# Two more places for streamed weight chunks, and both chunks of the last gate loaded at the end of the mixing stage, in an eight-core layer kernel

## The chip, the cores and the metric

The kernel runs on all 8 cores of one Trainium2 chip; each core computes one block of 128 tokens of a sequence of 1024. The metric is the device time of the slowest core in microseconds (us), median over runs.

## The reference, cut to what matters

```python
h = rms_norm(x, norm_mix_g)
q, k, v, z, xbc, dt_raw, g_att, g_ssm = split(h @ w_in)
o_att = window_attention(q, k, v, ...) @ w_o_attn
o_ssm = ssd_mixer(z, xbc, dt_raw, ...) @ w_o_ssm
mixed = sigmoid(g_att) * o_att + sigmoid(g_ssm) * o_ssm
x = x + mixed @ w_out
x = x + peer(rms_norm(x, norm_ffn_g), w_peer_q, sub_keys, peer_u, peer_v)
ple_gate = sigmoid(rms_norm(x, norm_ple_g) @ w_ple_gate)
x = x + (p @ w_ple) * ple_gate
```

`peer` picks, for every token and each of 8 heads, 16 of 16384 experts by two short key searches, fetches the u and v rows of each (1024 numbers apiece), and adds up gelu(u . h) * gate * v: 128 expert rows per token.

## The kernel before, in words

Everything is float32. The program has three stages, each written as one function per engine, and the engines meet through semaphores.

- The **prefix stage** (`prefix_stage`, to about 333 us) projects all 1024 tokens onto the state-space inputs and runs the scan, ending with four additions `states_added` (L841).
- The **mixing stage** (`mix_stage`, to about 468 us) makes 18 outputs of the core's own 128 tokens on TensorE (`output(o)`), from weight chunks of 128 x 4096 numbers (2 MB) that pass through on-chip memory: chunk 0 for keys and values, 1 and 2 queries, 3 to 6 z, 7 to 10 the gates of the branches, 11 to 14 the state-space output, 15 and 16 the attention output, 17 and 18 the output projection. Where more precision is wanted (`SPLITS`), ScalarE first copies the rounded part of a chunk (L1290) and VectorE makes the rest (L1453); then each block takes three multiplications (L1096 to L1098).
- The **expert stage** (`peer_stage`) uses chunks 19 to 22 (`QUERY_CHUNK` = 19, two heads in each: `queries(head)`, L1714) for the queries, and chunks 23 and 24 (`GATE_CHUNK` = 23) for the last gate. Its main loop goes over 128 slots, in rounds of four and at the end of one. For each slot GpSimd gathers 128 rows of 8 KB (u and v of one expert per token, L1650) into one of 8 row slots (`RING`); VectorE takes the dot product (L1966); ScalarE writes a diagonal matrix of weights (L1836); TensorE adds the v rows with it (L1756, two multiplications a slot). A gather into a used row slot waits until the slot's old rows were both dotted and multiplied (L1669, L1670). At rounds 22 to 29 ScalarE and VectorE split the gate chunks (L1848, L1997).

The chunks are loaded by SyncE, one after the other in the order 0 to 24, by `Stream.load` (L136); SyncE also issues small loads between them. There are 4 places: chunk c lies in place (c + 2) % 4, so its load waits until chunk c - 4 was last used (`wait_used`). Chunks 0 to 3 are loaded in the prefix stage, 4 to 22 in `mix_stage.sync`, 23 and 24 in `peer_stage.sync`, where they wait for the queries of heads 1 and 3:

```python
for c in (GATE_CHUNK, GATE_CHUNK + 1):
    sp.wait_ge(queried, 2 * (c - stream.PLACES - QUERY_CHUNK) + 2)
    stream.load(sp, a["w_stream"], c)
```

Ahead of chunk 19, SyncE waits for output 11 (`made(BY_ACT - 1)`) and loads the core's own tokens `x_own` (0.5 MB) and the embedding weights `w_ple` (1 MB, into the place of `halo_h`). After chunk 10 it loads 1.7 MB of inputs of the expert stage (`experts.load`). On TensorE the order around the stages' border is: outputs 12 to 17, with `sum_up(3)` of the attention behind output 12, the transposes of x1, `first_queries` (head 0, L1686), `scores(0)`, `queries(1)`, `scores(1)`, `begin_sum`, then round 0, ahead of which come the queries of head 2. Head h from 2 on is asked for in round 4(h - 2), so chunk 22 is first used in round 16.

Of the kernel before, what the change touches and what calls it, by code (L numbers as in the profile page):

```python
# [29 lines left out]
P = 128  # L30
# [79 lines left out]
class Stream:  # L110
# [5 lines left out]
    PLACES = 4  # L116

    def __init__(self, nc, ctx):

        with nc.sbuf_tensor("split_input", [P, 2, KD, T], F32R) as split_input:  # L120
            self.split_input = split_input[:]
            self.rounded = split_input[:].rearrange("p s (r k) (t n) -> p (s r) (k t) n", r=self.PLACES // 2, n=HALF)
        self.places = ctx.enter_context(nc.sbuf_tensor("stream", [P, self.PLACES, KD, HALF], F32))[:]
        self.arrived = [ctx.enter_context(nc.semaphore(f"stream_arrived{r}")) for r in range(self.PLACES)]

    def place(self, c):

        return self.places[:, (c + self.PLACES // 2) % self.PLACES, :, :]

    def rest(self, c):  # L130

        return self.rounded[:, (c + self.PLACES // 2) % self.PLACES, :, :]

    def load(self, engine, weights, c):

        engine.dma_start(flat(self.place(c)), weights[c * P:(c + 1) * P, :]).then_inc(self.arrived[c % self.PLACES], 16)  # L136

    def wait(self, engine, c):
        engine.wait_ge(self.arrived[c % self.PLACES], 16 * (c // self.PLACES + 1))
# [774 lines left out]
class ExpertInputs:  # L914
# [13 lines left out]
    def load(self, engine, a):  # L928
# [5 lines left out]
        self.all = 16 * (len(loads) + 1)  # L934

    def load_embedding(self, engine, a):
# [3 lines left out]
def mix_stage(nc, program, a, const, stream, banks, experts, halo_h, rstd_col, y, bias, x1, mixed, x_t, product, states_added,  # L940
# [8 lines left out]
    with ExitStack() as memory:  # L949
# [21 lines left out]

        with nc.sbuf_tensor("mix_early_high", [P, KD, HALF], F32R) as early_place:
# [4 lines left out]
        prob = sb("prob", [P, 2, 4, 2 * P])  # L977
        top, neg_top, sink_gap, sink_exp, denom, inverse = (
            sb(what, [P, 2, 4]) for what in ("top", "neg_top", "sink_gap", "sink_exp", "denom", "inverse"))
        gates = sb("gates", [P, 2, D])  # L980
        y_mean, y_root, y_aux = (sb(what, [P, GROUPS]) for what in ("y_mean", "y_root", "y_aux"))
# [5 lines left out]
        with nc.sbuf_tensor("mix_own_parts", [P, 2, KD, P], F32R) as own_place:  # L987
# [3 lines left out]

        s_acc = ps("s_acc", [P, 4, 2 * P])
# [4 lines left out]
        (high_made, rest_made, first_used, high_kept, own_high, own_split, x_own_in, small_in, act_taken, dve_taken, qk_squared,  # L997
         qk_inverted, qk_rooted, qk_normed, turned, turn_kept, scores_made, scaled, topped, exped, probs_ready, probs_turned,
         probs_kept, summed_up, drained, zeroed, gated, y_squared, y_averaged, y_logged, gates_open, y_rooted, y_normed, mixed_ready, x1_made,
         chain) = (  # L1000
            sem(s) for s in (
                "high_made", "rest_made", "first_used", "high_kept", "own_high", "own_split", "x_own_in", "small_in", "act_taken",
                "dve_taken", "qk_squared", "qk_inverted", "qk_rooted", "qk_normed", "turned", "turn_kept", "scores_made",
                "scaled", "topped", "exped", "probs_ready", "probs_turned", "probs_kept", "summed_up", "drained", "zeroed",
# [40 lines left out]
        def sync(sp):  # L1045
            for c in range(stream.PLACES, GATE_CHUNK):
                wait_used(sp, c - stream.PLACES)
                if c == QUERY_CHUNK:

                    sp.wait_ge(product, made(BY_ACT - 1))  # L1050
                    sp.dma_start(x_own[:], a["x_own"]).then_inc(x_own_in, 16)
                    experts.load_embedding(sp, a)
                stream.load(sp, a["w_stream"], c)
                if c == stream.PLACES:
                    sp.wait_ge(states_added, GROUPS)
# [172 lines left out]
        def take(act, o):  # L1228
# [14 lines left out]
            else:  # L1243
                branch_of, half = divmod(o - 8, 2)
                act.activation(gates[:, branch_of, half * HALF:(half + 1) * HALF], source,
                               ACT.Sigmoid if o == BY_ACT - 1 else ACT.Copy, scale=own).then_inc(act_taken, 1)

        def scalar(act):
# [46 lines left out]
            def exps(s):  # L1295
                b = s % 2
                act.wait_ge(topped, s + 1)
                if s == 0:
                    act.wait_ge(zeroed, 1)
# [26 lines left out]
            def open_gates():  # L1326
                act.wait_ge(act_taken, BY_ACT - 1)
                act.activation(gates[:, 0, :], gates[:, 0, :], ACT.Sigmoid).then_inc(gates_open, 1)
                act.activation(gates[:, 1, 0:HALF], gates[:, 1, 0:HALF], ACT.Sigmoid).then_inc(gates_open, 1)
# [50 lines left out]
        def vector(dve):  # L1380
# [96 lines left out]
            def take(o):  # L1477
# [4 lines left out]
                if kind == "os":  # L1482
                    dve.wait_ge(gates_open, 1)
                    dve.tensor_tensor(branch[:, part], banks[:, o % 2, :], gates[:, 0, part], ALU.mult).then_inc(dve_taken, 1)
                elif kind == "oa":
                    dve.wait_ge(gates_open, 2)
                    dve.wait_ge(act_taken, BY_ACT)
                    link(dve.tensor_tensor(mixed[:, part], banks[:, o % 2, :], gates[:, 1, part], ALU.mult))
                    dve.sem_inc(dve_taken, 1)
                    dve.tensor_tensor(mixed[:, part], mixed[:, part], branch[:, part], ALU.add).then_inc(mixed_ready, 1)  # L1490
                else:
                    dve.wait_ge(x_own_in, 16)
                    dve.tensor_tensor(x1[:, part], banks[:, o % 2, :], x_own[:, part], ALU.add).then_inc(x1_made, 1)

            dve.memset(prob[:, :, :, 0:HALO], 0.0).then_inc(zeroed, 1)
# [65 lines left out]
def peer_stage(nc, program, a, const, stream, gate_acc, experts, x1, x_t, x_parts, x2, out_dram, stored, x_t_kept, x1_made):  # L1561

    name = "peer"
    with ExitStack() as memory:
# [25 lines left out]
        rows = sb("rows", [P, RING, 2 * D])  # L1590
        h = sb("h", [P, D])
        mean, inverse, root, aux = (sb(what, [P, 2]) for what in ("mean", "inverse", "root", "aux"))
        query = sb("query", [P, 2, 2, P])
        score = sb("score", [P, PEER_HEADS, 2, KEYS])
        best = sb("best", [P, 2, TOP])
# [52 lines left out]
        def gpsimd(pool):  # L1648
# [11 lines left out]
            for slot in range(SLOTS):  # L1660
# [126 lines left out]
        def scalar(act):  # L1787
# [4 lines left out]
            for half in two:  # L1792
                act.wait_ge(x1_made, half + 1)
                square_half(ple, x1, half, x1_squares).then_inc(x1_squared, 1)
# [23 lines left out]
            for n, slots in enumerate(ROUNDS):  # L1818
                first, end = slots[0], slots[-1] + 1
                if first == 2 * TOP:  # L1820
                    act.wait_ge(ple_made, 1)
                    act.activation(ple[:], flat(gate_acc[:, :, :]), ACT.Copy).then_inc(ple_kept, 1)
# [236 lines left out]
def build_layer(nc, a, out):  # L2059
    rel_row = nc.dram_tensor("scratch_rel_row", (Q_HEADS, ROW_COLS), F32, kind="Internal").ap()  # L2060
    sums = nc.dram_tensor("scratch_sums", (SSM_HEADS, P), F32, kind="Internal").ap()
    with ExitStack() as ctx:
# [11 lines left out]
        with nc.sbuf_tensor("x_parts", [P, 2, KD, P], F32R) as x_parts_place:  # L2074
            x_parts = x_parts_place[:]
# [130 lines left out]
```

## Time and profile before

| | us |
|---|---|
| median of 3 runs (917.74 to 921.8) | 919.91 |
| the profiled execution, its own time | 915.94 |
| its span, slowest core (core 5) | 914.4 |
| spans of the 8 cores | 906.0 to 914.4 |
| TensorE busy on core 5 | 771.9 |
| VectorE / ScalarE / GpSimd busy | 570.6 / 293.0 / 182.5 |
| read from HBM by core 5 | 211.69 MB |

The profile shows one execution on its slowest core. "Busy" of an engine is the time with an instruction in flight; the DMA share is the mean over the core's 16 DMA engines of the time in which a packet is under way. Queue q1 carries what SyncE issues, q0 what GpSimd issues. A start time of a DMA instruction on SyncE is when it is issued, not when its data land.

### The profile page before, as it was taken

Reading aid. Unit: us, or ns where it says so; the run is one execution under the profiler, and the core shown is the slowest. Engines: PE = TensorE matmul, PEld = TensorE weight load, DVE = VectorE, ACT = ScalarE, POOL = GpSimd, SP = SyncE. Lnnn points to the kernel's source line nnn. Section 1 sums busy time; section 2 is a strip of 40 time slices with the busy share of each in tenths; the row PEclk is TensorE's granted clock in tenths of the full one; section 3 lists DMA queues with packets and bytes.
Section 4 is the critical chain, followed back from the end, with each engine's and each line's share of the span. In section 5 each row is a group of like instructions: output and inputs, shape, how many; then the busy total and the mean of one; then the engine's idle time right before and its main releaser. Section 6 shows DMA issues by size and latency. Waiting matters only on the chain.

```text
span 914.4 us, 10159 instructions; the slowest of 8 cores (906.0 to 914.4 us)
## 1 busy us (share of the span) xinstructions
PE 771.9 (84%) x3078; PEld 507.5 (55%) x3078; DVE 570.6 (62%) x1016; ACT 293.0 (32%) x536; POOL 182.5 (20%) x176
## 2 busy tenths in 40 slices
PE   7999999999999999999981585787768778766877
PEld 6678888888888757657770242243424234222325
DVE  5577686685766637688956554565655465575553
ACT  7244331321313137677612121021212021222423
POOL 0307000000000000000011441443334423343330
PEclk8999999999999999999995998897988979798799
DMA  8603320111100679988999999999999999999991
GB/s 246 179 24 101 132 68 25 53 41 47 47 1 1 188 246 323 316 292 283 325 343 342 312 341 335 326 335 326 342 332 335 340 326 328 341 330 316 330 341 58
DMA packets 31702, 212.93 MB, mean 233 GB/s; under 512 B 4528, under 2 KB 6160, under 8 KB 12064
## 3 DMA queue, kind: packets, MB, share of 16 engines
q0 software_dynamic: 20096, 138.04, 45.5%
q1 hardware_dynamic: 11408, 74.23, 24.9%
q8 instruction: 26, 0.43, 0.2%
q14 instruction: 28, 0.23, 0.1%
q10 hardware_dynamic: 144, 0.00, 0.0%
HBM read 211.69 MB, written 0.57 MB: 232 GB/s over the span
## 4 chain that ended last, share of the span: by engine, by line
PE 49%; DMA 28%; DVE 9%; issue 7%; ACT 4%; POOL 2%; DVEq 0%; POOLq 0%; ACTq 0%; SPq 0%
DMA peer_rows<-in_peer_uv,peer_expert 22%; PE prefix_odd_banks L369 12%; PE banks L369 11%; PE peer_expert_acc L1756 8%; DMA stream<-in_w_stream 3%; DVE peer_rows L1966 3%; PE prefix_sums L525 3%; POOL peer_rows L1650 2%; PE banks L1077 2%; PE prefix_turn L487 2%; PE banks L1096 2%; PE banks L1097 2%; PE banks L1098 2%; DMA peer_rows<-in_peer_uv,peer_expert_half 2%; PE banks L400 2%
## 5 line engine op out<-in xcount | busy, mean ns | idle before, releaser
L1756 PE MATMUL peer_expert_acc<-peer_rows,peer_diagonal 128*128 128x512 f32 x508 | 269.1, 689 | 123.3 <-ACT peer_diagonal L1836 123.1
L1756 PEld LDWEIGHTS peer_expert_acc<-peer_rows,peer_diagonal 128*128 128x128 f32 x508 | 109.4, 222 | 275.7 <-issue 275.7
L1650 POOL DMA_INDIRECT peer_rows<-in_peer_uv,peer_expert x126 | 146.8, 1165 | 547.4 <-DVE peer_expert L1906 292.3
L1966 DVE SCALAR_TENSOR_TENSOR peer_rows<-peer_rows,peer_h 128x1024 f32<-128x1024 f32 x128 | 154.9, 1225 | 126.0 <-DMA peer_rows<-in_peer_uv,peer_expert 123.7
L1831 ACT ACTIVATE peer_hidden<-peer_hidden 128x4 f32<-128x4 f32 (+1 forms) x41 | 8.4, 205 | 301.4 <-DVE peer_rows L1966 301.4
L369 PE MATMUL banks<-split_input,prefix_w_hi 128*128 128x512 f32 x320 | 89.9, 402 | 3.4 <-ACT split_input L597 2.2
L369 PE MATMUL prefix_odd_banks<-split_input,prefix_w_hi 128*128 128x512 f32 x320 | 90.3, 404 | 0.0
L756 DVE SCALAR_TENSOR_TENSOR prefix_conv<-prefix_padded,prefix_taps,prefix_conv 128x1024 f32<-128x1024 f32 x60 | 77.1, 1285 | 6.3
L369 PEld LDWEIGHTS banks<-split_input,prefix_w_hi 128*128 128x128 f32 x320 | 59.7, 190 | 18.7 <-issue 5.3
L369 PEld LDWEIGHTS prefix_odd_banks<-split_input,prefix_w_hi 128*128 128x128 f32 x320 | 60.2, 190 | 15.8 <-issue 2.0
L369 PE MATMUL banks<-split_input,prefix_w_lo 128*128 128x512 f32 x160 | 50.7, 398 | 0.0
L369 PE MATMUL prefix_odd_banks<-split_input,prefix_w_lo 128*128 128x512 f32 x160 | 50.6, 398 | 0.0
L1836 ACT ACTIVATE peer_diagonal<-const_identity,peer_active 128x128 f32<-128x128 f32 x127 | 41.5, 391 | 18.7 <-DVE peer_active L1972 18.0
L586 ACT ACTIVATE prefix_w_hi<-prefix_w_raw 128x1024 fp32r<-128x1024 f32 x20 | 21.2, 1058 | 71.6 <-PE prefix_odd_banks L369 40.6
L624 ACT ACTIVATE prefix_conv<-prefix_conv 128x1024 f32<-128x1024 f32 x16 | 17.0, 1061 | 67.7 <-DVE prefix_conv L756 67.6
L1453 DVE TENSOR_TENSOR split_input<-stream,mix_high 128x2048 fp32r<-128x2048 f32 x16 | 36.1, 2286 | 3.4 <-ACT mix_high L1290 3.4
L1077 PE MATMUL banks<-stream,halo_h 128*128 128x512 f32 x80 | 35.7, 595 | 0.0
L369 PEld LDWEIGHTS banks<-split_input,prefix_w_lo 128*128 128x128 f32 x160 | 30.3, 190 | 7.4
L369 PEld LDWEIGHTS prefix_odd_banks<-split_input,prefix_w_lo 128*128 128x128 f32 x160 | 30.3, 190 | 7.4
L1290 ACT ACTIVATE mix_high<-stream 128x2048 fp32r<-128x2048 f32 x16 | 29.8, 1911 | 12.0 <-PE banks L1098 9.6
L737 DVE TENSOR_TENSOR prefix_padded<-prefix_odd_banks,prefix_rstd 128x1024 f32<-128x1024 f32 x10 | 12.2, 1224 | 31.0 <-PE prefix_odd_banks L369 30.9
L703 DVE TENSOR_TENSOR prefix_w_lo<-prefix_w_raw,prefix_w_hi 128x1024 fp32r<-128x1024 f32 x20 | 24.9, 1246 | 4.9 <-DVE prefix_conv L756 2.9
(362 smaller groups left out, 1054.8 us busy)
## 6 DMA issues: line engine op xcount, KB each, us to landing
stream<-in_w_stream SPq DMA_DIRECT2D x25, 2048.0 KB, 13.0
prefix_w_raw<-in_w_xbc SPq DMA_DIRECT2D x24, 512.0 KB, 4.0
prefix_staging<-in_x_t SPq DMA_DIRECT2D x8, 512.0 KB, 5.6
prefix_square<-scratch_sums POOLq DMA_DIRECT2D x4, 512.0 KB, 5.0
peer_rows<-in_peer_uv,peer_expert POOLq DMA_INDIRECT x126, 11.3
halo_h<-in_x_t SPq DMA_DIRECT2D x1, 1024.0 KB, 8.8
bias<-scratch_rel_row POOLq DMA_DIRECT2D x1, 1024.0 KB, 7.7
experts_keys<-in_peer_keys SPq DMA_DIRECT2D x1, 1024.0 KB, 13.0
```

What stands on the lines that cost most here:

```text
L369: mm = pe.matmul(bank(n)[:, half * HALF:(half + 1) * HALF], w[:, order(n) % 2, k * P:(k + 1) * P], h[:, k, half * HALF:(half + 1) * HALF], ...
L525: pe.matmul(sums[:, slot, :], b_nat[:, c, g, :], x_scaled[:, j % 2, c, :], start=(c == 0), stop=(c == OWN - 1))
L586: act.activation(w_hi[:, order(n) % 2, :], w_raw[:, n % RAW, :], ACT.Copy).then_inc(high, 1)
L703: dve.tensor_tensor(w_lo[:, order(n) % 2, :], w_raw[:, n % RAW, :], w_hi[:, order(n) % 2, :].bitcast(F32), ALU.subtract).then_inc(low, 1)
L756: ins = dve.scalar_tensor_tensor(out=out, in0=source[:, k:k + count], scalar=tap[:, k:k + 1], in1=out, op0=ALU.mult, op1=ALU.add)
L1077: mm = pe.matmul(banks[:, o % 2, :], halo_h[:, k, P:], stream.columns(c, k), start=(k == 0), stop=(k == KD - 1))
L1290: act.activation(high_part(c, half), stream.place(c)[:, HALVES[half], :], ACT.Copy).then_inc(high_made, 1)
L1453: dve.tensor_tensor(stream.rest(c)[:, half, :], stream.place(c)[:, half, :], high_part(c, i).bitcast(F32), ALU.subtract).then_inc(rest_mad ...
L1650: pool.indirect_dma_start(rows[:, slot % RING, :], None, a["peer_uv"], bass.IndirectOffsetOnAxis(ap=expert[:, slot:slot + 1], axis=0)).the ...
L1756: mm = pe.matmul(expert_acc[:, half, :], diagonal[:, slot % DIAGONALS, :], rows[:, slot % RING, D + half * HALF:D + (half + 1) * HALF], st ...
L1836: act.activation(diagonal[:, slot % DIAGONALS, :], const.identity, ACT.Copy, scale=active[:, slot:slot + 1]).then_inc(diagonal_made, 1)
L1966: dve.scalar_tensor_tensor(out=u, in0=u, scalar=1.0, in1=h[:], op0=ALU.mult, op1=ALU.mult, accum_out=hidden[:, slot:slot + 1]).then_inc(do ...
```

## The change

Six places take the part of four. Chunks 0 to 18 go round five places, the fifth in memory that the prefix stage had used before (so its first load waits for `states_added`); it lasts into the expert stage. Chunk 19 goes to a sixth, which lies over row slots 4 and 5 of the gathers, and is the only one there; chunk 20 goes to the fifth, 21 to 24 to the other four. So a load waits for the chunk that last had its place: for chunks 5 to 18 that is c - 5, for 20 to 24 it is c - 6 (14 to 18). The gate chunks are loaded by `mix_stage.sync`. Chunk 19 waits for `summed_up` (the end of the attention) in place of a used chunk; `x_own` and `w_ple` are still loaded ahead of it. The gather into row slot 4 waits for the queries of head 1.

Besides, tiles share memory: one half of `gates` lies in `x_t`, `ple` lies in `w_ple`, `gated` in the stack of the stages, and the memory kept for GpSimd's DMA descriptors (`dynamic_dma_scratch_size`) is given as 8192 bytes a partition, where nothing was given before. `x_own` now counts on the semaphore `experts.arrived`, so VectorE's `take(16)` and `take(17)` wait for all of the expert inputs. The memset of `prob` is waited for by VectorE itself, no longer by ScalarE.

```diff
@@ -113,7 +113,9 @@
-    PLACES = 4
+    PLACES, FIFTH, SIXTH = 4, 4, 5
...
+    PLACE_OF = (4 * (2, 3, 0, 1, FIFTH))[:19] + (SIXTH, FIFTH, 2, 3, 0, 1)
@@ -121,22 +123,29 @@
-        self.arrived = [ctx.enter_context(nc.semaphore(f"stream_arrived{r}")) for r in range(self.PLACES)]
+        self.arrived = [ctx.enter_context(nc.semaphore(f"stream_arrived{r}")) for r in range(self.PLACES + 2)]
+        self.fifth = self.fifth_rest = self.sixth = None
...
+    def occupants(self, c):
...
+        return [b for b in range(c) if self.PLACE_OF[b] == self.PLACE_OF[c]]
...
-        return self.places[:, (c + self.PLACES // 2) % self.PLACES, :, :]
+        if self.PLACE_OF[c] == self.SIXTH:
+            return self.sixth
+        return self.fifth if self.PLACE_OF[c] == self.FIFTH else self.places[:, self.PLACE_OF[c], :, :]
...
-        return self.rounded[:, (c + self.PLACES // 2) % self.PLACES, :, :]
+        return self.fifth_rest if self.PLACE_OF[c] == self.FIFTH else self.rounded[:, self.PLACE_OF[c], :, :]
...
-        engine.dma_start(flat(self.place(c)), weights[c * P:(c + 1) * P, :]).then_inc(self.arrived[c % self.PLACES], 16)
+        engine.dma_start(flat(self.place(c)), weights[c * P:(c + 1) * P, :]).then_inc(self.arrived[self.PLACE_OF[c]], 16)
...
-        engine.wait_ge(self.arrived[c % self.PLACES], 16 * (c // self.PLACES + 1))
+        engine.wait_ge(self.arrived[self.PLACE_OF[c]], 16 * (len(self.occupants(c)) + 1))
@@ -931,9 +940,10 @@
-        self.all = 16 * (len(loads) + 1)
...
-    def load_embedding(self, engine, a):
+        self.all = 16 * (len(loads) + 2)
...
+    def load_last(self, engine, a, x_own):
+        engine.dma_start(x_own[:], a["x_own"]).then_inc(self.arrived, 16)
@@ -969,16 +979,18 @@
+        prob = sb("prob", [P, 2, 4, 2 * P])
...
-        prob = sb("prob", [P, 2, 4, 2 * P])
...
-        gates = sb("gates", [P, 2, D])
-        y_mean, y_root, y_aux = (sb(what, [P, GROUPS]) for what in ("y_mean", "y_root", "y_aux"))
+        gates = (flat(x_t[:, :, :]), sb("gates", [P, D]))
+        y_norm = sb("y_norm", [P, 3, GROUPS])
+        y_mean, y_root, y_aux = (y_norm[:, n, :] for n in range(3))
@@ -989,19 +1001,23 @@
+        with nc.sbuf_tensor("mix_fifth_rest", [P, KD, HALF], F32R) as fifth_rest:
+            stream.fifth_rest = fifth_rest[:]
+        stream.fifth = sb("fifth", [P, KD, HALF])
@@ -1043,16 +1059,19 @@
-            for c in range(stream.PLACES, GATE_CHUNK):
-                wait_used(sp, c - stream.PLACES)
+            for c in range(stream.PLACES, GATE_CHUNK + 2):
+                if stream.occupants(c):
+                    wait_used(sp, stream.occupants(c)[-1])
+                if c == stream.PLACES:
+                    sp.wait_ge(states_added, GROUPS)
...
-                    sp.dma_start(x_own[:], a["x_own"]).then_inc(x_own_in, 16)
-                    experts.load_embedding(sp, a)
+                    experts.load_last(sp, a, x_own)
...
+                    sp.wait_ge(summed_up, KV_HEADS)
...
-                    sp.wait_ge(states_added, GROUPS)
@@ -1295,8 +1314,6 @@
-                if s == 0:
-                    act.wait_ge(zeroed, 1)
@@ -1481,18 +1498,18 @@
-                    dve.tensor_tensor(branch[:, part], banks[:, o % 2, :], gates[:, 0, part], ALU.mult).then_inc(dve_taken, 1)
+                    dve.tensor_tensor(branch[:, part], banks[:, o % 2, :], gates[0][:, part], ALU.mult).then_inc(dve_taken, 1)
...
-                    link(dve.tensor_tensor(mixed[:, part], banks[:, o % 2, :], gates[:, 1, part], ALU.mult))
+                    link(dve.tensor_tensor(mixed[:, part], banks[:, o % 2, :], gates[1][:, part], ALU.mult))
...
-                    dve.wait_ge(x_own_in, 16)
+                    dve.wait_ge(experts.arrived, experts.all)
...
-            dve.memset(prob[:, :, :, 0:HALO], 0.0).then_inc(zeroed, 1)
+            link(dve.memset(prob[:, :, :, 0:HALO], 0.0))
@@ -1588,10 +1605,14 @@
+        OF_QUERIES = range(4, 6)
+        stream.sixth = flat(rows[:, OF_QUERIES[0]:OF_QUERIES[-1] + 1, :]).rearrange("p (k n) -> p k n", n=HALF)
...
+        x1_squares, x2_squares = sb("x1_squares", [P, 2]), sb("x2_squares", [P, 2])
@@ -1606,13 +1627,11 @@
-        x1_squares, x2_squares = sb("x1_squares", [P, 2]), sb("x2_squares", [P, 2])
-        ple = sb("ple", [P, D])
...
-        gate_high = (stream.rest(GATE_CHUNK - 1), stream.rest(GATE_CHUNK + 2))
...
-        gated = sb("gated", [P, D])
+        gate_high = (stream.rest(QUERY_CHUNK + 1), stream.rest(QUERY_CHUNK + 2))
...
+        ple = flat(experts.w_ple[:, 0:2, :])
@@ -1635,10 +1654,6 @@
-            for c in (GATE_CHUNK, GATE_CHUNK + 1):
...
-                sp.wait_ge(queried, 2 * (c - stream.PLACES - QUERY_CHUNK) + 2)
-                stream.load(sp, a["w_stream"], c)
@@ -1664,6 +1679,9 @@
+                if slot == OF_QUERIES[0]:
...
+                    pool.wait_ge(queried, 2)
@@ -2071,8 +2089,8 @@
-        with nc.sbuf_tensor("x_parts", [P, 2, KD, P], F32R) as x_parts_place:
-            x_parts = x_parts_place[:]
+        with nc.sbuf_tensor("x_parts", [P, 2, KD, P], F32R) as x_parts_place, nc.sbuf_tensor("gated", [P, D], F32) as gated_place:
+            x_parts, gated = x_parts_place[:], gated_place[:]
@@ -2187,7 +2205,7 @@
-    nc = bass.Bass("TRN2", target_bir_lowering=False)
+    nc = bass.Bass("TRN2", target_bir_lowering=False, dynamic_dma_scratch_size=8192)
```

The change in SyncE's order, from the last chunks of the mixing stage on. Before (`stream` is the four places, `in_w_stream` the weights):

```order
L136 DMA stream<-in_w_stream 128x4096 [waits mix_first_used]
L136 DMA stream<-in_w_stream 128x4096 [waits mix_product]
L1051 DMA mix_x_own<-in_x_own 128x1024 [waits mix_product]
L937 DMA halo_h<-in_w_ple 128x2048
L136 DMA stream<-in_w_stream 128x4096
L136 DMA stream<-in_w_stream 128x4096 [waits mix_product] x3
L136 DMA stream<-in_w_stream 128x4096 [waits peer_queried] x2
L1645 DMA out<-peer_gated 128x512 [waits peer_finished]
```

Now (`mix_fifth` is the fifth place, `peer_rows` here the sixth):

```order
L145 DMA stream<-in_w_stream 128x4096 [waits mix_product]
L145 DMA stream<-in_w_stream 128x4096 [waits mix_first_used]
L946 DMA mix_x_own<-in_x_own 128x1024 [waits mix_product]
L947 DMA halo_h<-in_w_ple 128x2048
L145 DMA peer_rows<-in_w_stream 128x4096 [waits mix_summed_up]
L145 DMA mix_fifth<-in_w_stream 128x4096 [waits mix_product]
L145 DMA stream<-in_w_stream 128x4096 [waits mix_product] x4
L1660 DMA out<-gated 128x512 [waits peer_finished]
```

The two loads that waited for `peer_queried` now wait for outputs of the mixing stage, as the loads ahead of them do, and chunk 18 (the last ahead of `x_own`) waits for the first half of output 13 instead of its end.

GpSimd's order at the start of the gathers, now (before, the six gathers from slot 2 on stood in one row without a wait):

```order
L1665 DMA peer_rows<-in_peer_uv,peer_expert 128x2048 [waits peer_routed] x2
L1665 DMA peer_rows<-in_peer_uv,peer_expert 128x2048 x2
L1665 DMA peer_rows<-in_peer_uv,peer_expert 128x2048 [waits peer_queried]
L1665 DMA peer_rows<-in_peer_uv,peer_expert 128x2048 x3
L1665 DMA peer_rows<-in_peer_uv,peer_expert 128x2048 [waits peer_routed,peer_dotted,peer_multiplied]
```

The fifth gather has a wait of its own; nothing else of GpSimd's moved.

## Rows read from the trace of the kernel before

**Rows 1.** The page: GB/s of all DMA in 40 equal slices of the span.
```profile
GB/s 246 179 24 101 132 68 25 53 41 47 47 1 1 188 246 323 316 292 283 325 343 342 312 341 335 326 335 326 342 332 335 340 326 328 341 330 316 330 341 58
```

**Rows 2.** Windows: us, busy (count) of PE, PEld, DVE, ACT, POOL; clock, DMA share, GB/s.
```profile
337.00:338.00 1.00, 1.00 (x3) 0.38 (x2) 0.82 (x1) 1.00 (x2) 0.00 (x0) 1.00 0.49 180
...
338.00:409.00 71.00, 71.00 (x294) 44.88 (x292) 52.78 (x77) 51.10 (x92) 0.00 (x0) 1.00 0.97 318
409.00:412.00 3.00, 2.46 (x19) 1.63 (x19) 2.79 (x10) 2.97 (x5) 0.00 (x0) 1.00 0.14 49
...
434.00:476.00 42.00, 38.00 (x204) 30.91 (x202) 30.00 (x53) 18.32 (x21) 1.31 (x2) 1.00 1.00 333
...
570.00:700.00 130.00, 98.83 (x238) 45.74 (x238) 75.54 (x193) 27.29 (x73) 47.46 (x41) 0.85 1.00 333
```

**Rows 3.** Groups of instructions of core 5, 488 to 880 us: busy, mean ns, idle before.
```profile
L1756 PE MATMUL peer_expert_acc<-peer_rows,peer_diagonal 128*128 128x512 f32 x486 | 258.5, 693 | 118.7 <-ACT peer_diagonal L1836 118.7
L1966 DVE SCALAR_TENSOR_TENSOR peer_rows<-peer_rows,peer_h 128x1024 f32<-128x1024 f32 x123 | 148.8, 1225 | 122.3 <-DMA peer_rows<-in_peer_uv,peer_expert 120.1 <-DVE peer_place L1886 1.2 <-DVE peer_index L1886 1.0
```

**Rows 4.** SyncE's loads, in order of time: start, duration; chunk 4, then 16 to 24.
```profile
335.30 0.33 SPq L136 DMA_DIRECT2D stream<-in_w_stream  x1
...
424.66 0.33 SPq L136 DMA_DIRECT2D stream<-in_w_stream  x1
...
431.43 0.33 SPq L136 DMA_DIRECT2D stream<-in_w_stream  x1
...
436.97 0.33 SPq L136 DMA_DIRECT2D stream<-in_w_stream  x1
...
442.58 0.33 SPq L1051 DMA_DIRECT2D mix_x_own<-in_x_own  x1
...
448.74 0.33 SPq L136 DMA_DIRECT2D stream<-in_w_stream  x1
...
459.69 0.33 SPq L136 DMA_DIRECT2D stream<-in_w_stream  x1
...
462.92 0.33 SPq L136 DMA_DIRECT2D stream<-in_w_stream  x1
...
472.88 0.33 SPq L136 DMA_DIRECT2D stream<-in_w_stream  x1
...
548.81 0.33 SPq L136 DMA_DIRECT2D stream<-in_w_stream  x1
```

**Rows 5.** DMA queues and issues of core 5, 545 to 565 us (last column: us to landing).
```profile
q1 hardware_dynamic: 144, 2.10, 26.6%
...
peer_rows<-in_peer_uv,peer_expert POOLq DMA_INDIRECT x6, 18.6
```

**Rows 6.** The same view, 570 to 875 us.
```profile
peer_rows<-in_peer_uv,peer_expert POOLq DMA_INDIRECT x98, 10.7
```

**Rows 7.** Instructions in order of time at the waits that the change adds or moves.
```profile
332.82 0.69 DVE L841 TENSOR_TENSOR y<-y,prefix_from_state 128x512 f32<-128x512 f32 x1 [0.26 <-DVE prefix_from_state L835]
...
337.18 1.23 DVE L1458 TENSOR_TENSOR mix_own_parts<-halo_h,mix_own_parts 128x1024 fp32r<-128x1024 f32 x1 [3.12 <-ACT mix_own_parts L1293]
...
424.51 1.09 PE L1166 MATMUL mix_o_acc<-mix_prob_t,mix_v 128*64 128x256 f32 x8
...
459.79 0.69 DVE L1493 TENSOR_TENSOR y<-banks,mix_x_own 128x512 f32<-128x512 f32 x1 [3.31 <-PE banks L1098]
...
469.06 3.74 PE L1714 MATMUL peer_query_acc<-x_t,stream 128*128 128x128 f32 x32
...
479.38 0.93 POOL L1650 DMA_INDIRECT peer_rows<-in_peer_uv,peer_expert  x1 [0.27 <-issue]
```

**Rows 8.** GpSimd's gathers: durations min/median/max in ns, first and last start.
```profile
L1650 POOL DMA_INDIRECT peer_rows<-in_peer_uv,peer_expert x126: 932/938/1980, 473.0 to 873.9; - x126
L1655 POOL DMA_INDIRECT peer_rows<-in_peer_uv,peer_expert_half x4: 938/965/1923, 875.7 to 879.9; - x4
```

**Rows 9.** Who waited for whom, core 5, 488 to 880 us: total, times, longest.
```profile
POOL peer_rows L1650 <- issue: 19.4, 41, 2.7
```

More of the change, by code:

```diff
@@ L995, in mix_stage @@
         turn = ps("turn", [P, 4, P])
-        (high_made, rest_made, first_used, high_kept, own_high, own_split, x_own_in, small_in, act_taken, dve_taken, qk_squared,
+        (high_made, rest_made, first_used, high_kept, own_high, own_split, small_in, act_taken, dve_taken, qk_squared,
          qk_inverted, qk_rooted, qk_normed, turned, turn_kept, scores_made, scaled, topped, exped, probs_ready, probs_turned,
-         probs_kept, summed_up, drained, zeroed, gated, y_squared, y_averaged, y_logged, gates_open, y_rooted, y_normed, mixed_ready, x1_made,
+         probs_kept, summed_up, drained, gated, y_squared, y_averaged, y_logged, gates_open, y_rooted, y_normed, mixed_ready, x1_made,
          chain) = (
             sem(s) for s in (
-                "high_made", "rest_made", "first_used", "high_kept", "own_high", "own_split", "x_own_in", "small_in", "act_taken",
+                "high_made", "rest_made", "first_used", "high_kept", "own_high", "own_split", "small_in", "act_taken",
                 "dve_taken", "qk_squared", "qk_inverted", "qk_rooted", "qk_normed", "turned", "turn_kept", "scores_made",
-                "scaled", "topped", "exped", "probs_ready", "probs_turned", "probs_kept", "summed_up", "drained", "zeroed",
+                "scaled", "topped", "exped", "probs_ready", "probs_turned", "probs_kept", "summed_up", "drained",
                 "gated", "y_squared", "y_averaged", "y_logged", "gates_open", "y_rooted", "y_normed", "mixed_ready", "x1_made", "chain"))
@@ L1244, in take @@
                 branch_of, half = divmod(o - 8, 2)
-                act.activation(gates[:, branch_of, half * HALF:(half + 1) * HALF], source,
+                act.activation(gates[branch_of][:, half * HALF:(half + 1) * HALF], source,
                                ACT.Sigmoid if o == BY_ACT - 1 else ACT.Copy, scale=own).then_inc(act_taken, 1)
@@ L1327, in open_gates @@
                 act.wait_ge(act_taken, BY_ACT - 1)
-                act.activation(gates[:, 0, :], gates[:, 0, :], ACT.Sigmoid).then_inc(gates_open, 1)
-                act.activation(gates[:, 1, 0:HALF], gates[:, 1, 0:HALF], ACT.Sigmoid).then_inc(gates_open, 1)
+                act.activation(gates[0], gates[0], ACT.Sigmoid).then_inc(gates_open, 1)
+                act.activation(gates[1][:, 0:HALF], gates[1][:, 0:HALF], ACT.Sigmoid).then_inc(gates_open, 1)
             take(act, 1)
@@ L1558, with peer_stage @@
 LOWEST = -3e38
-def peer_stage(nc, program, a, const, stream, gate_acc, experts, x1, x_t, x_parts, x2, out_dram, stored, x_t_kept, x1_made):
+def peer_stage(nc, program, a, const, stream, gate_acc, experts, x1, x_t, x_parts, gated, x2, out_dram, stored, x_t_kept, x1_made):
     name = "peer"
@@ L1793, in scalar @@
                 act.wait_ge(x1_made, half + 1)
-                square_half(ple, x1, half, x1_squares).then_inc(x1_squared, 1)
+                square_half(gated, x1, half, x1_squares).then_inc(x1_squared, 1)
             act.wait_ge(inverted, 1)
@@ L1821, in scalar @@
                     act.wait_ge(ple_made, 1)
-                    act.activation(ple[:], flat(gate_acc[:, :, :]), ACT.Copy).then_inc(ple_kept, 1)
+                    act.activation(ple, flat(gate_acc[:, :, :]), ACT.Copy).then_inc(ple_kept, 1)
                 if first % TOP == 0:
@@ L2083, in build_layer @@
                                             product, states_added, x_t_kept)
-        peer, first_queries = peer_stage(nc, program, a, const, stream, banks, experts, x1, x_t, x_parts, x2, out, stored,
+        peer, first_queries = peer_stage(nc, program, a, const, stream, banks, experts, x1, x_t, x_parts, gated, x2, out, stored,
                                          x_t_kept, x1_made)
```

## The prediction

> **What bounds the kernel now.** I read the DMA first, because the change moves loads and little else. Over the whole span the page's slices show two stretches: mostly below 200 GB/s in the prefix stage, and from the 16th slice (about 343 us) to the last but one always 280 to 345 [rows 1]. The windows sharpen that. From 434 us, the last stretch of the mixing stage, to 476 us the DMA share is 1.00 at 333 GB/s; in a quiet piece of the expert stage, 570 to 700 us, it is 1.00 at the same 333 GB/s, while PE is busy 98.83 of 130 us and DVE 75.54 [rows 2]. One is plain loads on SyncE's queue, with no loop behind them; the other is GpSimd's gathers. That both run at one rate says that the rate is the path's, not the loop's. The groups of the expert stage agree: a slot costs DVE 1.225 us and PE 2 x 0.693 = 1.39 us, a gather of 128 x 8 KB = 1.049 MB costs 1.049 / 0.333 = 3.15 us of the DMA, and DVE's and PE's idle time there ends with a landing, or with a diagonal that came of one [rows 3]. So **the expert stage is bound by bytes**, all that pass from the first gather (issued at 473.0 us) to the last (879.9 us) [rows 8].
>
> The mixing stage is not. From 338 to 409 us PE is busy 71.00 of 71.00 us while the DMA is at 0.97; and the DMA has holes: 0.14 from 409 to 412 us, for want of a free place [rows 2]. A byte that is loaded in a hole of the mixing stage costs nothing, one that is loaded beside the gathers costs 1 / 0.333 GB/s.
>
> **The change, part by part.**
>
> *Where the stream stands when the gathers begin.* A load's packets start some 2.2 us after its issue: chunk 4 is issued at 335.30 [rows 4] and the queue, empty until then, is busy for half of the microsecond from 337 [rows 2]. Before: chunk 17 is issued at 431.43, so it starts at 433.7, and from then on the queue is never dry. Ahead of the end of chunk 23 lie chunks 17 and 18, `x_own` and `w_ple` (1.57 MB), and 19 to 23: 7 x 2.097 + 1.57 = 16.25 MB, 48.8 us at 333 GB/s, which ends at 482.5. Chunk 24 comes alone, issued at 548.81 [rows 4], beside the gathers.
>
> Now: each load waits for one chunk earlier, so chunk 17 takes chunk 16's time (424.66) and chunk 18 takes 17's (431.43). Chunk 17 then starts at 426.9 and takes 6.3 us (2.097 / 0.333), to 433.2; chunk 18 starts at 433.7. Chunk 19 has no chunk to wait for and goes out behind `x_own` and `w_ple`, about 432.5; chunk 20 waits for 14, as chunk 18 did (436.97); 21 waits for 15, as `x_own` did (442.58); 22, 23 and 24 take the times of 20, 21 and 22: 448.74, 459.69, 462.92 [rows 4]. Their turns in the queue come at 451, 458, 464, 470 and 476 us, so all are issued well before. From 433.7 there lie ahead of the end of chunk **24**: 18, the 1.57 MB, 19 to 24, again 16.25 MB and again to 482.5. The backlog that the first gathers meet is the same as before, and one chunk is no longer to come. That is the gain: **2.10 MB at 333 GB/s = 6.3 us**. The trace shows that such a chunk is paid for in full: in the 20 us around it queue q1 carries 2.10 MB in 26.6% of the engines' time, and gathers take 18.6 us from issue to landing, against 10.7 later [rows 5, 6].
>
> *The earlier loads, 4 to 16*, gain 5 to 11 us each, and TensorE nothing: it waited for none of them. I count 0. Cover: PE itself, 71 of 71 us. Chunk 4 can go once `states_added` is reached, 333.51, 1.8 us sooner than before; the three small loads behind it go with it.
>
> *`x_own`, `w_ple`*: 11 us earlier, and VectorE's first use at 459.79 [rows 7] now waits for all of the expert inputs. They land by 445 or so: 0. What stands behind that wait, should it be late, is `keep_x1` and the queries, us for us.
>
> *The new waits.* SyncE's for the end of the attention: those products run at 424.51 to 425.60, chunk 18 holds SyncE until 431.43: 0, with 6 us of cover. Chunks 20 to 24 are queued behind it. GpSimd's ahead of slot 4: the queries of head 1 end at 472.80, slot 4 is issued at 479.38: 0, with 6.6 us of cover; slots 5 to 7 stand behind it. VectorE's own wait after the memset lies in an idle stretch of 3.12 us [rows 7]: 0. ScalarE loses a wait that was met.
>
> *Shared tiles*: `x_t` is first written by `keep_x1(0)`, which stands behind output 16 on VectorE, and the gates' last reader there is output 15; `ple` and `gated` are used by the same instructions as before. 0. I know no row for the **smaller descriptor memory**: between nothing (no more than eight gathers are ever under way, 8 x 128 rows over 16 engines, 64 row packets for each) and the rival C below. I take 0, as GpSimd's waits that end with no cause that the profile shows are at most 2.7 us long, and 41 of them come to 19.4 us [rows 9].
>
> Sum: -6.3 us. Against the profiled execution: span 914.4 to 908.1, its own time 915.94 to 909.6. The median of the runs shown is 4.0 above that execution; kept, it gives **913.6 us**. On DMA the Trainium skill ("DMA: Bandwidth & Descriptors", Where 436 GB/s comes from) puts a core's share of the HBM that two cores use at about 358 GB/s. This trace shows 333; by the page the chunk would be worth 5.9 us and the time 914.0.
>
> What a measurement of this kernel can tell from no change is about 0.5%, 4.6 us, so the forecast is not far beyond it.
>
> **The rivals.**
>
> *A. The gathers' loop sets the pace, not the bytes.* Eight row slots come round once in 25 us: landing, dot product, diagonal, products, next issue. If that chain were the limit, a chunk beside it would be hidden and its removal worth nothing: 919.9. For it: nearly all of GpSimd's waits are for a row slot, so the slots are always in use (only 19.4 us have no such cause [rows 9]). Against it: the share of 1.00 and the equal rate [rows 2], and the longer landings around chunk 24 [rows 5, 6].
>
> *B. The holes close altogether.* With five places the queue might hardly run dry from 336 us on. Then 21 chunks and 3.3 MB of small loads, 47.3 MB, would be through at 336 + 142 = 478 us, not 482.5: 4.5 us more, 909.1. Against it: chunks 15 and 16 still wait for chunks 10 and 11, and the queue would be dry before each.
>
> *C. Slower: the halved descriptor memory makes GpSimd stop.* If the descriptors come round in half as many gathers, and GpSimd drains its queue each time, one or two more drains of a landing each (10.7 us [rows 6]) come in: +10.7 or +21.4, less 6.3: 924.3 or 935.0. It decides from the point where eight gathers no longer fit; below that every round stops. Against it: no drain is seen before. The Trainium skill ("Debugging Trainium Hangs", Descriptor Overflow) warns of patterns that have too many descriptors for a carve-out of 16 KiB a partition; this change sets 8. No run here shows such an overflow.
>
> *D. It doesn't act:* if a wait in SyncE's order held chunk 19 to past 450 us, chunk 24 would be back among the gathers. The times above leave 6 us on the wait and 18 in the queue. It would give A's time, and is counted with A.
>
> **How the numbers follow.** Forecast 0.68, A with D 0.13, B 0.12, C 0.07. Within the forecast's case the rate (slices of 312 to 342 GB/s between 480 and 890 us, with 333 in the long window) moves it little, the runs' own spread (917.74 to 921.8) more: 911 to 916.5. About one seventh of it falls above 915.3, that is within 0.5%. Faster: 0.68 x 6/7 + 0.12 = 0.70. Within 0.5%: 0.10 + 0.13 = 0.23. Slower: 0.07. The range goes down to B (908.5) and up to just under A (919); C and part of A are left out.
>
> **What would show it.** Right: chunk 24 issued at about 463 us, no load of SyncE between 464 us and the end but the output; the first gather at 473 as before, q1 empty at the same time as before, and the first dot products too; from 550 us on every round 6 us sooner; the last gather at 873 to 874. The hole at 409 to 412 is gone or smaller. Wrong: the last gather at 880 in spite of a missing chunk (A); a DMA share under 0.97 in the expert stage (C); q1 empty some 4 us sooner than before (B).

## The result and the profile after

The changed kernel takes 911.77 us (median of 4 runs, 910.59 to 912.68) against 919.91 us before (median of 3); the ratio is 0.9914, 95% interval 0.9899 to 0.9929, so about 7.9 us less. Predicted were 913.6 us and 6.3 us. Some runs come out slow, at 938 us or more, whatever the kernel (one of 979.7 us before), and all medians and ratios here leave them out. Two further comparisons of the same pair, among the experiments below, gave 0.9943 and 0.9931; the mean of the three is 0.9929, 6.5 us.

The profiled execution of after took 912.68 us, the longest of its four, where that of before was shorter than each of its timed runs. So the two traces differ by only 3.3 us of span, and they have to be read stage by stage. Windows of the slowest core, now core 7 (columns as in [rows 2]):

```profile
core 7 of [0, 1, 2, 3, 4, 5, 6, 7], span 911.1 us
...
338.00:409.00 71.00, 71.00 (x294) 45.06 (x293) 53.17 (x77) 51.69 (x93) 0.00 (x0) 1.00 1.00 329
409.00:412.00 3.00, 2.88 (x18) 1.47 (x17) 2.79 (x9) 2.97 (x5) 0.00 (x0) 1.00 0.79 300
...
418.00:421.00 3.00, 2.28 (x11) 1.66 (x10) 3.00 (x3) 2.89 (x3) 0.00 (x0) 1.00 0.57 180
421.00:427.00 6.00, 6.00 (x30) 4.33 (x29) 5.90 (x7) 3.23 (x3) 0.00 (x0) 1.00 0.78 311
...
434.00:476.00 42.00, 37.62 (x196) 31.00 (x195) 28.56 (x44) 18.19 (x20) 0.83 (x1) 0.96 1.00 327
...
570.00:700.00 130.00, 99.64 (x246) 46.39 (x245) 74.74 (x192) 26.61 (x70) 51.75 (x42) 0.84 0.99 331
```

The DMA share of 338 to 409 us rose from 0.97 to 1.00, the hole at 409 to 412 us shrank (0.14 to 0.79 [rows 2]), and holes ahead of chunks 16 and 17 stayed (0.57 from 418 to 421 us, 0.78 from 421 to 427). TensorE was not held up from 338 to 409 us, before or after: busy 71.00 of 71.00 us. In 434 to 476 us its granted clock was 0.96 of full where before it was 1.00: part of the stretch ran at 1.2 instead of 2.4 GHz.

SyncE's loads, in order of time (chunks 17, 18, x_own, 19, 20, 21, 22; then 23 and 24 merged in one row):

```profile
424.88 0.33 SPq L145 DMA_DIRECT2D stream<-in_w_stream  x1
...
431.65 0.33 SPq L145 DMA_DIRECT2D stream<-in_w_stream  x1
432.06 0.38 SPq L946 DMA_DIRECT2D mix_x_own<-in_x_own  x1
...
433.01 0.38 SPq L145 DMA_DIRECT2D peer_rows<-in_w_stream  x1
437.24 0.33 SPq L145 DMA_DIRECT2D mix_fifth<-in_w_stream  x1
442.78 0.33 SPq L145 DMA_DIRECT2D stream<-in_w_stream  x1
449.00 0.33 SPq L145 DMA_DIRECT2D stream<-in_w_stream  x1
461.89 3.55 SPq L145 DMA_DIRECT2D stream<-in_w_stream  x2
```

Each is within 0.5 us of the time that the prediction took over from [rows 4], but the last two, which are 2 us late with the slower TensorE. The gathers of that core, and what the two queues carried around the first of them (second fence) and around 555 us (third):

```profile
L1665 POOL DMA_INDIRECT peer_rows<-in_peer_uv,peer_expert x126: 932/938/1984, 475.2 to 870.5; - x126
L1670 POOL DMA_INDIRECT peer_rows<-in_peer_uv,peer_expert_half x4: 936/1016/1807, 872.3 to 876.6; - x4
```

```profile
q1 hardware_dynamic: 180, 2.46, 50.5%
q0 software_dynamic: 278, 2.09, 45.6%
```

```profile
q0 software_dynamic: 936, 6.83, 99.9%
...
peer_rows<-in_peer_uv,peer_expert POOLq DMA_INDIRECT x7, 12.1
```

The second fence is the view of 476 to 490 us: SyncE's queue still had 2.46 MB to bring, as it had 2.24 MB in the kernel before from 476 us on, whose first gather came 2.2 us sooner. So the backlog that the gathers met was about the same (3.1 and 3.0 MB at the first gather, means of the eight cores). The third is that of 545 to 565 us: no load of SyncE is left there, and the gathers land 12.1 us after issue, not 18.6 [rows 5]. From the first gather to the last it is 401.4 us (475.2 to 876.6) against 406.9 [rows 8]: 5.5 us less, while the first gather came 2.2 us later. That is the 3.3 us of the spans. One sign that the prediction named is missed in this pair of traces: the last gather was to start at 873 to 874 us, and it started at 876.6. Over all eight cores the first gather starts at 472.1 us before and 472.6 after (means), the last at 875.8 and 873.6, which is 2.2 us sooner and not 6.3. The rate was lower in this trace: from 570 to 700 us, 332 GB/s as the mean of the cores where before it was 336. That is 1%, or some 4 us of the 400. GpSimd's waits ahead of the gathers that have no cause in the profile sum to 20.2 us in 40, much as before [rows 9], though the longest is now 6.0 us:

```profile
POOL peer_rows L1665 <- issue: 20.2, 40, 6.0
```

### The profile page after: what moved, and what is told of

Read it like the earlier page. It is cut to its first block, busy times and chain, and to the rows that moved or that the text cites. A ratio compares the mean times of both kernels' runs of the same rounds, so it can differ in the third digit from the quotient of the medians.

```text
span 911.1 us, 10159 instructions; the slowest of 8 cores (902.5 to 911.1 us)
## 1 busy us (share of the span) xinstructions
PE 773.8 (85%) x3078; PEld 508.4 (56%) x3078; DVE 570.5 (63%) x1016; ACT 292.7 (32%) x536; POOL 182.5 (20%) x176
## 4 chain that ended last, share of the span: by engine, by line
PE 54%; DMA 25%; DVE 8%; issue 6%; ACT 3%; POOL 2%; DVEq 0%; POOLq 0%; ACTq 0%; SPq 0%
DMA peer_rows<-in_peer_uv,peer_expert 22%; PE prefix_odd_banks L378 12%; PE banks L378 11%; PE peer_expert_acc L1774 10%; PE banks L1096 3%; PE prefix_sums L534 3%; DVE peer_rows L1984 2%; PE banks L1115 2%; PE banks L1116 2%; PE banks L1117 2%; PE prefix_turn L496 2%; DMA peer_rows<-in_peer_uv,peer_expert_half 2%; PE banks L409 2%; POOL peer_rows L1665 1%; DMA stream<-in_w_stream 1%
## 5 line engine op out<-in xcount | busy, mean ns | idle before, releaser
L1470 DVE TENSOR_TENSOR split_input<-stream,mix_high 128x2048 fp32r<-128x2048 f32 x14 | 31.6, 2286 | 3.5 <-ACT mix_high L1309 3.5
L746 DVE TENSOR_TENSOR prefix_padded<-prefix_odd_banks,prefix_rstd 128x1024 f32<-128x1024 f32 x10 | 12.2, 1224 | 31.7 <-PE prefix_odd_banks L378 31.5
L1309 ACT ACTIVATE mix_high<-stream 128x2048 fp32r<-128x2048 f32 x14 | 26.1, 1913 | 8.9 <-PE banks L1117 8.7
L534 PE MATMUL prefix_sums<-prefix_staging,prefix_b_nat 128*128 128x128 f32 x224 | 27.6, 275 | 0.0
```

The source lines that it names most:

```text
L534: pe.matmul(sums[:, slot, :], b_nat[:, c, g, :], x_scaled[:, j % 2, c, :], start=(c == 0), stop=(c == OWN - 1))
L1309: act.activation(high_part(c, half), stream.place(c)[:, HALVES[half], :], ACT.Copy).then_inc(high_made, 1)
L1470: dve.tensor_tensor(stream.rest(c)[:, half, :], stream.place(c)[:, half, :], high_part(c, i).bitcast(F32), ALU.subtract).then_inc(rest_mad ...
```

## The experiments

Three sets of runs, each on one chip with its own runs of the kernel before; sets 1 and 3 ran on the same chip, set 2 on another. Medians are compared within a set, ratios across sets. The theory, *bytes*: the DMA never rests from the end of the mixing stage to the last gather, so what counts is how many of the stream's bytes have gone by before, which is a question of holes in the mixing stage. Rival, *loop*: the eight row slots set the pace, and loads beside the gathers are free.

| kernel | set | ratio to before (95%) | median us |
|---|---|---|---|
| changed, again (e1) | 1 | 0.9943 (0.9925 to 0.9960) | 917.35 |
| no sixth place (e2) | 1 | 0.9952 (0.9935 to 0.9968) | 917.80 |
| chunk 24 late (e3) | 1 | 0.9950 (0.9932 to 0.9969) | 917.16 |
| before, smaller descriptor memory (e4) | 1 | 0.9988 (0.9964 to 1.0011) | 920.84 |
| four places in the round (e5) | 2 | 0.9998 (0.9986 to 1.0010) | 921.60 |
| two more loads (e6b) | 2 | 1.0059 (1.0042 to 1.0076) | 926.27 |
| no gate loads (e7b) | 2 | 0.9879 (0.9864 to 0.9894) | 910.62 |
| holes filled (e8) | 2 | 0.9925 (0.9908 to 0.9942) | 913.01 |
| changed, again (e9) | 3 | 0.9931 (0.9903 to 0.9958) | 915.59 |
| holes filled (e10) | 3 | 0.9901 (0.9878 to 0.9925) | 912.49 |
| two more loads (e11) | 3 | 1.0043 (1.0027 to 1.0059) | 926.39 |
| chunk 24 late (e12) | 3 | 0.9942 (0.9923 to 0.9962) | 917.04 |

**The changed kernel again.** No edit.

> The changed kernel once more, unedited, as the reference for the others on the same chip and for a second profile. Bytes (the stage of the gathers is paid by the bytes beside them): 6.3 us below before, ratio 0.993. The first result was 0.9914, some 1.6 us more than that; if that surplus is chance it goes, and the GB/s of the gathers, 331 in the first profile of the changed kernel against 335 before (mean of the cores), comes back to 335. If the surplus has a cause, it stays.

By the ratios, 5.3 us below before, and 6.4 in e9. From 570 to 700 us both traces carry 335 GB/s as the mean of the cores, above the 332 of the first profile. But e4, the kernel before in all but one setting, carries 338 in set 1, and all four traces of set 2 lie at 329 to 331. What sets these differences of about 1%, some 4 us of the 400, stays open. Whether the surplus over 6.3 us in the first result was chance is not shown: in sets 1 and 3 TensorE ran the mixing stage at a lower granted clock (last section), and the holes there are others.

**No sixth place.**

```diff
-    PLACE_OF = (4 * (2, 3, 0, 1, FIFTH))[:19] + (SIXTH, FIFTH, 2, 3, 0, 1)
+    PLACE_OF = 5 * (2, 3, 0, 1, FIFTH)
...
+            sp.wait_ge(queried, 2)
+            stream.load(sp, a["w_stream"], GATE_CHUNK + 1)
...
-                    pool.wait_ge(queried, 2)
```

> Five places in one round and no sixth: chunk 24 goes where chunk 19 lay and waits for the queries of head 1, about 473 us, and GpSimd's wait ahead of slot 4 is gone. Bytes: by 473 us the queue still holds chunks 22 and 23 (to 476) so that chunk 24 takes its turn without a gap: time as the changed kernel, within 1 us. The sixth place itself is what brings the gain: 6 us slower than the changed kernel, as before.

0.8 us above e1 by the ratios, with intervals that overlap: the sixth place is worth little or nothing. Chunk 24 was issued 0.1 us ahead of the first gather, while its queue still held chunk 23 (core 6, SyncE and the window of the border):

```profile
484.26 0.33 SPq L145 DMA_DIRECT2D mix_fifth<-in_w_stream  x1
```

```profile
476.00:488.00 12.00, 9.80 (x73) 8.31 (x71) 6.80 (x37) 2.10 (x6) 1.92 (x2) 1.00 1.00 354
```

**Chunk 24 back beside the gathers**, twice (e3, e12).

```diff
-            for c in range(stream.PLACES, GATE_CHUNK + 2):
+            for c in range(stream.PLACES, GATE_CHUNK + 1):
...
+            sp.wait_ge(queried, 4)
+            stream.load(sp, a["w_stream"], GATE_CHUNK + 1)
```

> The changed kernel with the load of chunk 24 held until the queries of head 3, about 548 us, as before. Bytes: one chunk beside the gathers again, but 12.6 us of backlog less ahead of them (chunk 23 ends at 476): the queue would be empty from 476 on but for the gathers, which take over at once, so 0 for the backlog's place and +6.3 us for the missing hole: the time of before, 6.3 us above the changed kernel. Loop: a chunk beside the gathers is hidden, so no difference from the changed kernel.

> The changed kernel with chunk 24 back at 548 us again. By the corrected count (a byte moved from just ahead of the gathers to beside them leaves their sum the same): equal to the changed kernel of this call, within 1 us.

The first expectation named the time of before under *bytes*, and that was my miscount, found when the result came: 917.16 against 917.35 us. The queue has hardly a hole from chunk 18 on in either kernel, so taking chunk 24 from the end of that row to 550 us takes 6.3 us off the backlog ahead of the gathers and puts 6.3 us among them. Expressed in full, *bytes* says no difference, as *loop* does, and the run tells nothing between the two. By the ratios e3 is 0.6 us above e1 and e12 1.0 us above e9, within the intervals. A small cost of this size has a place in the trace: without chunk 24 SyncE's queue has nothing left as the gathers begin. From 476 to 488 us the share is 0.87 and 0.88 in e3 and e12 (mean of the cores), against 0.99 in e1 and e9, which is 1.3 to 1.4 us of hole. The window on e3's slowest core (core 6), and its loads of the last four chunks, chunk 24 at 551 us:

```profile
476.00:488.00 12.00, 10.75 (x82) 9.47 (x82) 7.17 (x41) 2.09 (x6) 2.93 (x3) 1.00 0.91 315
```

```profile
452.15 98.95 SPq L145 DMA_DIRECT2D stream<-in_w_stream  x4
```

What both do tell is that moving the load is not what pays.

**The smaller descriptor memory alone**, in the kernel before.

```diff
-    nc = bass.Bass("TRN2", target_bir_lowering=False)
+    nc = bass.Bass("TRN2", target_bir_lowering=False, dynamic_dma_scratch_size=8192)
```

> The kernel before with dynamic_dma_scratch_size=8192 and nothing else. Bytes: no difference from before, within 0.2%. If GpSimd had to drain: 10 us or more slower. If the smaller memory itself brings part of the gain (the surplus of 1.6 us): up to 2 us faster.

0.9988, with 1 inside the interval: no drain, and no gain that can be told.

**Four places in the round, both gate chunks still early.**

```diff
-    PLACE_OF = (4 * (2, 3, 0, 1, FIFTH))[:19] + (SIXTH, FIFTH, 2, 3, 0, 1)
+    PLACE_OF = (5 * (2, 3, 0, 1))[:19] + (SIXTH, FIFTH, 1, 2, 3, 0)
```

> The changed kernel with the fifth place taken out of the round: chunks 0 to 18 go round four places as before, 19 to the sixth, 20 to the fifth, 21 to 24 to the four; both gate chunks are still loaded in the mixing stage. Bytes that fill holes: the loads up to 18 are issued when they were before, the holes stay, and the queue holds one chunk more at the first gather: the time of before, ratio 0.999 to 1.001. Gate chunks out of the gathers' stage (the step as the prediction's heading put it): 6.3 us faster than before, as the changed kernel.

0.9998, interval 0.9986 to 1.0010. This separates the two halves of the change: without the fifth place in the round of chunks 4 to 18 the gain is gone, and the early loading alone brings none. With e3 and e12, where the early loading of chunk 24 is gone and the gain stays to within about 1 us, the gain is the fifth place's. The windows of its slowest core, then those of the changed kernel's (first result), then those of the kernel before:

```profile
334.00:404.00 70.00, 70.00 (x280) 43.73 (x279) 49.10 (x74) 47.98 (x74) 0.00 (x0) 1.00 0.93 299
404.00:434.00 30.00, 28.49 (x135) 20.67 (x135) 25.37 (x33) 23.92 (x39) 0.00 (x0) 1.00 0.77 274
```

```profile
334.00:404.00 70.00, 70.00 (x280) 43.65 (x280) 49.11 (x73) 48.45 (x76) 0.00 (x0) 1.00 0.97 319
404.00:434.00 30.00, 29.16 (x139) 21.19 (x138) 25.78 (x35) 24.04 (x37) 0.00 (x0) 1.00 0.89 300
```

```profile
334.00:404.00 70.00, 70.00 (x280) 43.51 (x279) 48.66 (x73) 48.81 (x77) 0.00 (x0) 1.00 0.94 305
404.00:434.00 30.00, 28.63 (x138) 21.10 (x137) 25.58 (x33) 24.01 (x36) 0.00 (x0) 1.00 0.77 259
```

From 334 to 434 us e5 carried 70 x 0.299 + 30 x 0.274 = 29.2 MB and the kernel before 29.1 MB, but the changed kernel 70 x 0.319 + 30 x 0.300 = 31.3 MB. As means of all eight cores it is 29.7, 29.7 and 31.7 MB. The difference is one chunk. In e5 that chunk is still queued when the gathers begin, as the expectation had it: after 476 us SyncE's queue of core 7 brings 4.47 MB, where the changed kernel's brings 2.46.

**Two more loads beside the gathers**, twice (e6b, e11).

```diff
+            for n in (1, 2):
+                sp.wait_ge(queried, 2 + 2 * n)
+                sp.wait_ge(stream.arrived[stream.FIFTH], 16 * (3 + n))
+                stream.load(sp, a["w_stream"], QUERY_CHUNK + 1)
+            sp.wait_ge(stream.arrived[stream.FIFTH], 16 * 6)
...
+                    act.wait_ge(stream.arrived[stream.FIFTH], 16 * 6)
```

> The changed kernel with two more loads of 2.1 MB beside the gathers (chunk 20 again into its own place, after the queries of head 3 and of head 5). Bytes: 2 x 6.3 = 12.6 us slower than the changed kernel, about 0.8% slower than before. Loop: the two are hidden, at most 2 us slower than the changed kernel.

> The kernel with two more loads beside the gathers again. Bytes: 12.6 us above the changed kernel of this call; the first comparison, over two calls, gave 10.7 (1.0059 against 0.9943).

The added loads do fall among the gathers. The first of them on e11's core 0 is this one, the second follows at 661 us:

```profile
554.79 0.33 SPq L145 DMA_DIRECT2D mix_fifth<-in_w_stream  x1
```

In one set with the changed kernel: 926.39 against 915.59 us, 10.8 us for two, 5.4 a chunk. By the ratios it is 1.12% of 922.4, or 10.3 us, give or take 3. Set 2 has no run of the changed kernel; against the changed kernel's first result, which had the same clock in the mixing stage, e6b's ratio is 1.45% higher, 13.4 us. *Loop*, with at most 2 us, is out; *bytes*, with 12.6, lies between the two.

**Neither gate chunk loaded.** Leaves out the two loads; the last gate is computed from what the buffers of rounding rests (`stream.rest`) hold.

```diff
-            for c in range(stream.PLACES, GATE_CHUNK + 2):
+            for c in range(stream.PLACES, GATE_CHUNK):
...
-                    stream.wait(act, GATE_CHUNK + half)
...
-                                                       in0=stream.place(GATE_CHUNK + half)[:, k, :],
+                                                       in0=stream.rest(GATE_CHUNK + half)[:, k, :].bitcast(F32),
```

> The changed kernel without the loads of chunks 23 and 24 (the last gate is computed from what lies in their places; every instruction but the two loads is kept). Bytes: 12.6 us less work for the queue, but it then runs dry before the first gather's packets, which start no sooner: 7 to 9 us faster than the changed kernel. Loop: no difference.

0.9879: below the changed kernel by 5.9 us with the ratio of e1, by 4.8 with that of e9 and by 3.2 with the first result's, against 7 to 9 expected. The sign is right, the expected size was missed, and two chunks bring less than 12.6, since the queue now runs dry ahead of the gathers (core 6):

```profile
434.00:476.00 42.00, 38.34 (x205) 31.64 (x203) 28.21 (x41) 20.12 (x20) 0.00 (x0) 1.00 0.86 290
476.00:488.00 12.00, 5.97 (x40) 4.86 (x40) 9.44 (x42) 3.15 (x6) 7.92 (x8) 0.91 0.75 218
```

The shares 0.86 and 0.75 leave 42 x 0.14 + 12 x 0.25 = 8.9 us unused there. 12.6 less 8.9 would be 3.7 us, which lies among the three measurements; which part is chance I can't tell.

**The remaining holes filled**, twice (e8, e10).

```diff
-                    sp.wait_ge(product, made(BY_ACT - 1))
-                    experts.load_last(sp, a, x_own)
...
+                if c == 15:
+                    sp.wait_ge(product, made(BY_ACT - 1))
+                    experts.load_last(sp, a, x_own)
```

> The changed kernel with x_own and w_ple (1.57 MB) issued behind chunk 15 instead of behind chunk 18. Bytes that fill holes: they take the hole ahead of chunk 16 and the rests ahead of 17 and 18, 2 to 3 us in all, so 2 to 3 us faster than the changed kernel; chunks 16 to 18 land 2.5 us later, still 7 us ahead of their use. If places and not holes decide: no difference. If the later chunks 16 to 18 hold up the mixing stage: up to 2.5 us slower.

> The kernel with x_own and w_ple behind chunk 15 again. Bytes that fill holes: 2 to 3 us below the changed kernel of this call. If its earlier 0.9925 was only that chip: equal.

912.49 against 915.59 us in one set, 3.1 us less, with intervals of e9 and e10 that overlap. e8's 0.9925 lies among the changed kernel's own three ratios (0.9914, 0.9931, 0.9943) and shows no step of 2 to 3 us by itself. So a gain over the changed kernel is possible and not shown. The windows show that the holes did shrink, first on e8's slowest core, where they close, then on e10's (the last section has e9's to compare):

```profile
404.00:434.00 30.00, 29.11 (x140) 21.57 (x139) 25.80 (x33) 24.07 (x35) 0.00 (x0) 1.00 0.99 332
434.00:476.00 42.00, 37.63 (x197) 30.91 (x196) 28.33 (x46) 17.67 (x21) 1.03 (x1) 0.96 1.00 344
```

```profile
404.00:434.00 30.00, 29.16 (x140) 19.27 (x139) 26.05 (x41) 27.08 (x47) 0.00 (x0) 1.00 0.78 257
434.00:476.00 42.00, 40.00 (x183) 33.43 (x182) 29.57 (x27) 20.16 (x19) 0.00 (x0) 0.88 1.00 347
```

## Why the prediction was right, and where not

- *The expert stage is bound by bytes.* Shown by the two added chunks (10.3 and 13.4 us for two), and the rate of 331 GB/s at a share of 0.99 after.
- *The backlog at the first gather stays, and one chunk is no longer to come: 6.3 us.* 5.3, 6.4 and 7.9 us in three comparisons, 6.5 in the mean; with such a spread, a mean within 0.2 us of the forecast is in part luck. The mechanism shows in the bytes: from the first gather to the last core 5 before moved 135.0 MB and core 7 after 132.6 MB. The issue times came as taken over, and 545 to 565 us held no load. In the one pair of traces the last gather came only 2.2 us sooner (mean of the cores), with the lower rate beside it; what sets that rate stays open.
- *The earlier loads bring TensorE nothing.* So it was: ScalarE's longest wait for a chunk (2.2 us, at 449 us in the trace of before) went away, and TensorE's wait soon behind it stayed at 1.47 us. But the prediction put the gain on chunk 24 and a 0 on chunks 4 to 18. The two are one gain seen from its ends, and it is these loads that make it: with them undone and the gate chunks still early, in e5, it is gone. What pays is the time that the queue no longer stands empty: between 334 us and the first gather it was idle for 12.1 us before and 5.3 us after (mean of the cores, from the packets of the traces), and still for 11.4 us in e5.
- *Rival D* was priced wrongly: it gave a chunk 24 among the gathers the time of before. e3 and e12 have it there, and keep the gain to within about 1 us.
- *Rival A*, the loop, fell with e6b and e11. *Rival B*, no holes at all, was not what the change did (share 0.89 in 404 to 434 us), for the reason given; e8 comes near it by another step (0.99 there). *Rival C*, a stop for the smaller descriptor memory, fell with e4. The Trainium skill ("Debugging Trainium Hangs", Descriptor Overflow) warns that too many descriptors for their memory make a kernel hang. In e4 eight gathers of 128 rows each were under way with 8192 bytes a partition, and nothing hung or slowed.
- *The new waits, and the shared tiles, at 0.* e2, without GpSimd's wait, was no faster. The others were not undone one by one, but e5 carries them all and takes before's time to within 0.14%, 1.3 us.
- *The price of a chunk by the rate of the trace, 6.3 us.* By the about 358 GB/s of the Trainium skill ("DMA: Bandwidth & Descriptors", Where 436 GB/s comes from) it would be 5.9 us, an estimate. The measured 5.2 (half of 10.3), give or take 1.5, does not tell them apart, but the traces carry 325 to 339 GB/s over 570 to 700 us on any core of any run, and the measurement decides.

## What to carry to other kernels

Where a stage is bound by bytes, look for holes of the DMA in the stage ahead of it, and count the bytes gone by at the border: a prefetch pays only for what it puts into a hole, and moving a load within a stretch where the queue never rests pays next to nothing. Here the deeper round of buffers gave it all, though it brought TensorE nothing, and a small load moved to where the queue waits for a place closed holes, with a gain that the runs leave open. To test such a reading, add to the cost and undo each half alone.

## What was unexpected of the hardware

The mixing stage ran at a different speed in different sets, whatever the kernel. From 334 to 404 us every core of all eight traces of sets 1 and 3 (one chip) shows a granted clock of 0.87 to 0.92, part of the stretch at 1.2 instead of 2.4 GHz; every core of set 2 (another chip) and of the first comparison shows 1.00. The slowest core of e9:

```profile
334.00:404.00 70.00, 70.00 (x251) 45.29 (x250) 45.76 (x63) 40.77 (x61) 0.00 (x0) 0.87 0.93 309
404.00:434.00 30.00, 29.12 (x137) 18.59 (x136) 24.48 (x40) 26.51 (x49) 0.00 (x0) 1.00 0.64 247
434.00:476.00 42.00, 39.44 (x176) 32.27 (x177) 30.62 (x25) 21.56 (x18) 0.00 (x0) 0.92 0.95 317
```

TensorE was busy all the time, with 251 products where the first result has 280. Places came free later, so the holes are larger (0.64). The first gather starts 7.4 us later than in the first result's trace (480.0 against 472.6, means of the cores), the last only 1.3 us later (874.9 against 873.6). Two things can make up the difference. A slower mixing stage gives the queue more time, so that fewer of the stream's bytes are left beside the gathers; and the gathers of this trace ran 1% faster (335 against 332 GB/s), worth some 4 us. This is a reading of the traces; no run was made for it.
